# A hybrid encoder layer: the softplus of the next tile in the norm's place, and the last gate/up in parts of eight matmuls with tanh

## The chip, the cores and the metric

One Trainium2 chip runs the program on its 8 cores. Every core works through its own stream, so the cores share no data, and the time is the device time in microseconds (us) of the slowest core. Each core has five engines that run side by side: TensorE (PE; the load of its weights is PEld), VectorE (DVE), ScalarE (ACT), GpSimd (POOL), and SyncE (SP), which only issues DMAs here. TensorE writes to PSUM, eight banks of 128 x 512 float32; DVE and ACT read them out.

## The reference

```python
proj = jnp.einsum('bld,de->ble', x, w_in)
z, xbc, dt_raw, q, k, v = jnp.split(proj, in_proj_split_points(), axis=-1)
...
xbc = jax.nn.silu(conv)
...
dt = jax.nn.softplus(dt_raw.astype(f32) + dt_bias.astype(f32))
a = -jnp.exp(a_log.astype(f32))
y, new_ssm = ssd_scan(xs, dt, a, bm.reshape(bsz, seq, SSM_GROUPS, D_STATE),
                      cm.reshape(bsz, seq, SSM_GROUPS, D_STATE), ssm_state.astype(f32))
y = y + d_skip.astype(f32)[:, None] * xs
y = gated_rms_norm(y.reshape(bsz, seq, SSM_WIDTH), z, ssm_norm_w)
...
mixed = jnp.concatenate([y.astype(x.dtype), o.astype(x.dtype)], axis=-1)
out = jnp.einsum('ble,ed->bld', mixed, w_out)
...
return jnp.einsum('blf,fd->bld', jax.nn.silu(g) * u, w_down)
...
h = layer_norm(DEEPNORM_ALPHA * x + mix, ln1_g, ln1_b)
y = layer_norm(DEEPNORM_ALPHA * h + swiglu(h, w_gate, w_up, w_down), ln2_g, ln2_b)
```

The conv ahead of this is causal, over 4 frames; `o` is attention over the own chunk and a window of 128 frames. A core computes one stream of 4096 frames and 64 frames of a second, running stream (the sample). In the scan, the sums of dt * a within blocks (`cum`, and all differences of them, `seg`) are turned into decays by exp. swiglu is silu(gate) * up, and the down projection of that.

## The kernel before

The frames are cut into 8 tiles of 512; the sample is tile 0 and rides with tile 1. Weights are cut into 42 pieces of 0.5 MB (bf16) and pass through a ring of 7 slots. In tile 1 POOL loads them from float32 with a cast, and SP writes them back to HBM (`keep`); later tiles read these copies.

The whole program is one list, `ORDER`, of items `(stage, tile, index)`. Each engine's program walks the list and emits what it has to do for an item, so the list sets the order on every engine; semaphores do the rest. For a tile t the list holds

- the projections of t: q, k, v, dt, the conv input (`x`) and z, mixed with the end of the first norm of tile t-1 (`sm` its means on PE, `sv` its roots on ACT by Ln and Exp, `n1` its eight chunks);
- gate/up of tile t-1 (`gu`, 11 items of 4 chains of 8 matmuls, 128x512 each; banks in rotation, `rot["gu"] % 8`), mixed with the conv of t (`cv`, `cs`) and the second norm of t-2 (`n2`, `n3`);
- the mixer of t, four blocks of 128 frames, mixed with the down projection of t-1 (`dn`, 32 items of 5 or 6 matmuls). A block has the scores (`sc`, two items; exp on ACT), the transposes (`fa`), the segment sums (`L` on DVE, then `seg` on PE, exp on ACT, `MT` on DVE), attention times values (`pv`), the scan's output and state (`ya`, `st`), the gated norm (`bb` squares on ACT and the root on POOL, `gn` on ACT), the transposes of the result (`mt`) and the output projection (`oa`), and `os`, its sums for the first norm.

`before_stage` says how many items of `dn` stand ahead of each mixer stage. The mixer's stages claim PSUM in pairs of banks, three pairs in rotation (`two`); `dn` alternates between banks 0 and 1.

dt is worked out at the head of the mixer: `dta` is Exp and Ln on ACT (line 1200, 1203), then three small steps on DVE (1480 to 1489); `dtb` is two small matmuls (915, 916), two DVE steps (1497, 1499) and an Exp (1207). `L` (1507) waits for dt * a.

The last tile has no later tile behind it. So that its mixer (1373.5 to 1460.6 us in the profile) has dense work in it, ten gate/up columns of tile 7 (12 to 21) are kept out of `gu` as items `gv`: each is 8 matmuls of gate in bank 0 and 8 of up in bank 1 (line 1052), Silu on ACT (1354), one product on DVE (1687). Two stand ahead of the mixer and one ahead of each `gn` and `mt`. The down projection of tile 7 follows. The last tile's own gate/up and down (`dh`) close the program.

At the start, POOL issues the loads of 7 pieces, then that of the dt weights `wdt`, then more pieces (line 685, 698); PE's dt matmuls (905) wait for `wdt`.

## Time and profile before

| what | us |
|---|---|
| median of 3 runs | 1643.54 (1641.7 to 1644.04) |
| the profiled execution | 1642.13 |
| its span, slowest core | 1639.4 (the cores: 1627.5 to 1639.4) |
| PE busy | 1505.7 (92%) |
| DVE busy | 945.1 (58%) |
| ACT busy | 707.1 (43%) |
| POOL busy | 506.9 (31%) |
| mean granted clock of TensorE | 0.976 to 0.98 |

A term that is worked out from the trace is a difference to the profiled execution, 1642.13 us; the median lies 1.4 us above that. TensorE's matmuls are pipelined: a chain of 128x512 matmuls moves on by about 0.22 us each, although a record shows 0.38. A bracket behind a row of a timeline gives the idle time ahead of it and what ended that. A clock of 1.00 is 2.4 GHz and 0.5 is 1.2 GHz.

### The profile page before, as it was taken

Reading aid. Unit: us, or ns where it says so; the run is one execution under the profiler, and the core shown is the slowest. Engines: PE = TensorE matmul, PEld = TensorE weight load, DVE = VectorE, ACT = ScalarE, POOL = GpSimd, SP = SyncE. Lnnn points to the kernel's source line nnn. Section 1 sums busy time; section 2 is a strip of 40 time slices with the busy share of each in tenths; the row PEclk is TensorE's granted clock in tenths of the full one; section 3 lists DMA queues with packets and bytes.
Section 4 is the critical chain, followed back from the end, with each engine's and each line's share of the span. In section 5 each row is a group of like instructions: output and inputs, shape, how many; then the busy total and the mean of one; then the engine's idle time right before and its main releaser. Section 6 shows DMA issues by size and latency. Waiting matters only on the chain.

```text
span 1639.4 us, 32156 instructions; the slowest of 8 cores (1627.5 to 1639.4 us)
## 1 busy us (share of the span) xinstructions
PE 1505.7 (92%) x10858; PEld 851.3 (52%) x11025; DVE 945.1 (58%) x1369; ACT 707.1 (43%) x1210; POOL 506.9 (31%) x518
## 2 busy tenths in 40 slices
PE   5667899899999999999999999999999998799995
PEld 3445554566445654465445654466445654454464
DVE  4667444566727666476727666476727666644225
ACT  3434433444524444344524454345524454534314
POOL 1432101251603433052603432052603432124502
PEclk9888899999999999999999999999999998999998
DMA  9998479734762266423762266424762345324543
GB/s 190 241 161 138 116 175 202 203 104 142 219 212 78 92 174 206 159 78 117 219 216 80 91 180 206 154 79 125 224 205 79 103 147 167 104 78 148 205 155 103
DMA packets 71517, 249.04 MB, mean 152 GB/s; under 512 B 9264, under 2 KB 11600, under 8 KB 70896
## 3 DMA queue, kind: packets, MB, share of 16 engines
q1 hardware_dynamic: 57792, 200.80, 38.5%
q0 software_dynamic: 13280, 45.66, 15.1%
q8 instruction: 94, 1.54, 0.4%
q14 instruction: 63, 0.52, 0.1%
q10 hardware_dynamic: 288, 0.52, 0.1%
HBM read 244.39 MB, written 39.87 MB: 173 GB/s over the span
## 4 chain that ended last, share of the span: by engine, by line
PE 76%; DVE 9%; DMA 6%; issue 5%; ACT 2%; POOL 1%; SPq 0%; DVEq 0%; ACTq 0%; POOLq 0%
PE bank L1067 34%; PE bank L1095 14%; PE bank L1019 7%; PE bank L875 6%; DMA sb_slot<-wp 2%; DMA sb_wdt<-w_dt 2%; PE bank L865 2%; PE bank L1108 1%; PE bank L1052 1%; DVE sb_hb L1625 1%; DMA sb_hb<-x 1%; DVE sb_hb L1621 1%; PE bank L946 1%; PE bank L931 1%; PE bank L935 1%
## 5 line engine op out<-in xcount | busy, mean ns | idle before, releaser
L1067 PE MATMUL bank<-sb_hT,sb_slot 128*128 128x512 bf16 x2594 | 573.4, 380 | 13.5 <-ACT sb_uz L1145 5.6
L1067 PEld LDWEIGHTS bank<-sb_hT,sb_slot 128*128 128x128 bf16 x2656 | 259.4, 98 | 322.2 <-issue 15.2
L1647 DVE TENSOR_TENSOR sb_act<-sb_sgf,bank 128x512 bf16<-128x512 f32 x166 | 112.1, 685 | 300.2 <-PE bank L1067 292.3
L1095 PE MATMUL bank<-sb_act,sb_slot 128*128 128x512 bf16 x1178 | 276.4, 380 | 4.7 <-DVE sb_act L1647 1.2
L1364 ACT ACTIVATE sb_sgf<-bank 128x512 f32<-128x512 f32 x166 | 98.5, 595 | 304.1 <-PE bank L1067 303.9
L1469 DVE SCALAR_TENSOR_TENSOR sb_F<-sb_pre,sb_cf,sb_F 128x512 f32<-128x512 bf16 x192 | 195.3, 1023 | 19.0 <-ACT sb_F L1188 5.3
L1095 PEld LDWEIGHTS bank<-sb_act,sb_slot 128*128 128x128 bf16 x1232 | 117.6, 98 | 134.5 <-issue 8.5
L875 PE MATMUL bank<-sb_xT,sb_slot 128*128 128x512 bf16 x677 | 153.2, 382 | 6.4 <-ACT sb_xT L1130 4.2
L745 POOL TENSOR_SCALAR sb_rms<-sb_rss 128x2 f32<-128x2 f32 x33 | 7.2, 218 | 458.0 <-ACT sb_gn L1255 457.9
L1019 PE MATMUL bank<-sb_mix,sb_wout 128*128 128x128 bf16 x2112 | 126.8, 222 | 4.6 <-ACT sb_mix L1266 2.4
L1019 PEld LDWEIGHTS bank<-sb_mix,sb_wout 128*128 128x128 bf16 x2112 | 123.4, 100 | 13.9 <-issue 9.1
L675 POOL TENSOR_TENSOR sb_sq<-sb_sq 128x512 f32<-128x512 f32 (+1 forms) x68 | 71.2, 1047 | 142.7 <-ACT sb_sq L1278 136.8
L875 PEld LDWEIGHTS bank<-sb_xT,sb_slot 128*128 128x128 bf16 x704 | 68.0, 98 | 87.0 <-issue 10.0
L675 POOL TENSOR_TENSOR sb_run<-sb_run,sb_sq 128x512 f32<-128x512 f32 (+1 forms) x54 | 69.9, 1295 | 78.3 <-ACT sb_sq L1323 67.8
L787 POOL TENSOR_TENSOR sb_hb<-sb_hb,sb_run 128x512 f32<-128x512 f32 (+1 forms) x59 | 83.6, 1416 | 14.6 <-ACT sb_run L1338 14.2
L789 POOL TENSOR_TENSOR sb_hb<-sb_hb,sb_run 128x512 f32<-128x512 f32 (+1 forms) x59 | 81.5, 1381 | 8.5
L1595 DVE SCALAR_TENSOR_TENSOR sb_hb<-sb_hb,bank 128x1024 f32<-128x1024 f32 x32 | 39.1, 1221 | 68.8 <-PE bank L1019 65.9
L1297 ACT ACTIVATE sb_hT<-sb_hb,sb_cf 128x512 bf16<-128x512 f32 x64 | 46.1, 722 | 53.9 <-DVE sb_hb L1625 53.9
L1311 ACT ACTIVATE sb_sq<-sb_hb 128x512 f32<-128x512 f32 x49 | 30.9, 630 | 79.9 <-DVE sb_hb L1658 44.8
L1658 DVE SCALAR_TENSOR_TENSOR sb_hb<-bank,sb_ab,sb_hb 128x512 f32<-128x512 f32 x56 | 41.7, 745 | 40.2 <-PE bank L1095 40.2
L1607 DVE TENSOR_REDUCE sb_ss<-sb_hb 128x128 fp32r<-128x1024 f32 x32 | 62.8, 1962 | 0.8
L685 POOL DMA_DIRECT2D sb_slot<-wp x29 | 16.0, 555 | 151.8 <-PE bank L1079 77.8
(268 smaller groups left out, 2108.8 us busy)
## 6 DMA issues: line engine op xcount, KB each, us to landing
sb_slot<-wscr SPq DMA_DIRECT2D x311, 512.0 KB, 4.3
sb_hb<-x SPq DMA_DIRECT2D x32, 512.0 KB, 7.7
sb_slot<-wp POOLq DMA_DIRECT2D x29, 512.0 KB, 11.3
wscr<-sb_slot SPq DMA_DIRECT2D x29, 512.0 KB, 8.0
y<-sb_hb POOLq DMA_DIRECT2D x28, 512.0 KB, 3.9
sb_xT<-x POOLq DMA_DIRECT2D x28, 256.0 KB, 7.5
wscr<-wp POOLq DMA_DIRECT2D x13, 512.0 KB, 17.0
sb_hb<-w_out SPq DMA_DIRECT2D x1, 2048.0 KB, 27.3
```

The costliest lines, as they stand in the source:

```text
L675: e.tensor_tensor(out=dst, in0=a, in1=b, op=ALU.add).then_inc(mine, 1)
L787: e.tensor_tensor(out=y, in0=y, in1=mean2[:, hs], op=ALU.subtract).then_inc(pool_n2, 1)
L789: e.tensor_tensor(out=y, in0=y, in1=rstd2[:, hs], op=ALU.mult).then_inc(pool_n2, 1)
L875: m = e.matmul(pt[:, 0:T], sl[:, kc, cols(cc)], xT[:, kc, :] if t else xT_s[:, kc, :], start=kc == 0, stop=kc == 7)
L1019: m = e.matmul(pair(k)[:, cols(c)], wout[:, kc, cols(c)], mix[par][:, kc, :], start=kc == 0, stop=kc == 7)
L1067: m = e.matmul(pt, sl[:, kc, cols(jj)], hT[:, kc, :], start=kc == 0, stop=kc == 7)
L1095: m = e.matmul(pt, slot_f[slot_of(t, w)][:, k, :], act_b[:, f, :], start=f == 0, stop=f == 21)
L1297: e.activation(out=hT[:, i, :], in_=hb[t % 2][:, i, :], func=AF.Identity, bias=cf[:, B1C + i:B1C + i + 1], scale=1.0 / ALPHA).then_inc(act ...
L1364: e.activation(out=sg[jj], in_=bank(BK[("gu", t, j, 0)]), func=AF.Silu).then_inc(EV[("gu", t, j, 0)][0], 1)
L1469: e.scalar_tensor_tensor(out=acc[a][:, 0:T], in0=pre_of(t)[:, i, k:k + T], scalar=cf[:, CW + i * 4 + k:CW + i * 4 + k + 1], in1=acc[a][:, ...
L1607: e.tensor_reduce(out=(ss1[:, 0, cols(i)] if t else ss_s[:, 0, :]).bitcast(F32R), in_=src.rearrange("p c l -> p l c"), axis=AX.X, op=ALU.a ...
L1647: e.tensor_tensor(out=act_b[:, j, :], in0=sg[jj], in1=bank(BK[("gu", t, j, 1)]), op=ALU.mult).then_inc(EV[("gu", t, j, 1)][0], 1)
```

## The change

From tile 2 on, `dta` (Exp and Ln on ACT) stands right behind `sv`, the norm's roots. Its DVE steps are an item of their own, `dtm`, behind the last z. `dtb` (the two matmuls and DVE's two steps) stands behind the first `gu` and takes one bank from gate/up's rotation instead of a pair. The Exp of `cum` is an item `dte` behind the first `sc`. `L` of block 0 stands ahead of the mixer, and `seg` and `fa` of block 0 ahead of the first `dn`. The table `before` places `dn` by stage and block. The same steps of tile 1 keep their order.

In the last mixer, gate (`gg`) and up (`gv`) are items of 8 matmuls of their own, 20 in all, spread over all blocks until `ya` of block 3. Silu becomes tanh: ACT writes tanh(g/2), DVE adds 1 and multiplies by the gate bank, and a second step multiplies by 0.5 and the up bank. So bank 0 is emptied twice, and DVE has two steps in place of one.

`wdt` is loaded ahead of the first piece. The sample's rows `hbS` are 64 frames wide instead of 128, half of them unused before.

```diff
-        hbS = sb("hbS", [128, 8, 128])
+        hbS_all = sb("hbS", [128, 1024])
+        hbS = hbS_all[:, 0:512].rearrange("p (c l) -> p c l", c=8)
...
-            out += [("sm", u, 0), ("sv", u, 0)]
+            out += [("sm", u, 0), ("sv", u, 0), ("dta", t, 0)]
...
-            return out + [("z", t, 0), ("z", t, 1)]
+            return out + [("z", t, 0), ("z", t, 1), ("dtm", t, 0)]
...
                 gu.append(("gu", t - 1, i))
+                if i == 0 and t < NT:
+                    gu.append(("dtb", t, 0))
...
-            before_stage = {"dtb": 3, "ya": 1, "oa": 1, "pv": 1, "mt": 3}
+            before = {("sc", 1): 3, ("pv", 0): 3, ("ya", 0): 2, ("seg", 1): 2, ("pv", 1): 1, ("mt", 0): 3, ("ya", 1): 1,
+                      ("oa", 0): 1, ("pv", 2): 1, ("mt", 1): 3, ("ya", 2): 1, ("oa", 1): 1, ("pv", 3): 1, ("mt", 2): 3,
+                      ("ya", 3): 1, ("oa", 2): 1, ("mt", 3): 3}
...
-                first = main.pop([item[0] for item in main].index("sc"))
-                main = [first, ("dta", t, 0), ("dtb", t, 0)] + main
...
+                    ORDER.append(("L", t, 0))
+                    for item in (("L", t, 0), ("sc", t, 0), ("seg", t, 0)):
+                        main.remove(item)
+                    main = [("sc", t, 0), ("dte", t, 0), ("seg", t, 0)] + main
...
-                    left = [("gv", t - 1, j) for j in range(12, 22)]
+                    left = [(part, t - 1, j) for j in range(12, 22) for part in ("gg", "gv")]
...
-                        if item[0] in ("gn", "mt"):
-                            mixed.append(left.pop(0))
-                        mixed.append(item)
+                        n = (item[0] in ("pv", "mt", "ya") or item[0] == "sc" and item[2] % 2) + (
+                            item in (("pv", t, 0), ("seg", t, 1), ("pv", t, 1)))
+                        mixed += left[:n] + [item]
+                        left = left[n:]
...
+                    e.dma_start(out=wdt[:].rearrange("p k c -> p (k c)"), in_=w_dt_d[:, :]).then_inc(d_wdt, 16)
                     load_cast(0)
                     e.wait_ge(d_x[2], 16)
                     for n in range(1, RING):
                         load_cast(n)
-                    e.dma_start(out=wdt[:].rearrange("p k c -> p (k c)"), in_=w_dt_d[:, :]).then_inc(d_wdt, 16)
...
-                    k = two(("cum", t))
+                    if t == 1:
+                        k = two(("cum", t))
+                    else:
+                        k = claim([rot["gu"] % 8], ("cum", t))
+                        rot["gu"] += 1
...
-                elif st == "gv":
-                    for up in range(2):
+                elif st in ("gg", "gv"):
+                    up = int(st == "gv")
...
-                        pt = bank(claim([up], ("gu", t, i, up)))
+                    pt = bank(claim([up], ("gu", t, i, up), 2 - up))
...
-                elif st == "dtb":
+                elif st == "dte":
...
-                    e.activation(out=sg_late[i % 2], in_=bank(BK[("gu", t, i, 0)]), func=AF.Silu).then_inc(
+                    e.activation(out=sg_late[i % 2], in_=bank(BK[("gu", t, i, 0)]), func=AF.Tanh, scale=0.5).then_inc(
...
-                elif st == "dta":
-                    n, n_ = no("dta", t), nd(t)
+                elif st == "dtm":
+                    n, n_ = no("dtm", t), nd(t)
...
                 elif st == "gv":
+                    e.wait_ge(*ev_part(("gu", t, i, 0), 1))
+                    e.scalar_tensor_tensor(out=sg_late[i % 2], in0=sg_late[i % 2], scalar=1.0,
+                                           in1=bank(BK[("gu", t, i, 0)]), op0=ALU.add,
+                                           op1=ALU.mult).then_inc(EV[("gu", t, i, 0)][0], 1)
...
-                    e.tensor_tensor(out=act_b[:, i, :], in0=sg_late[i % 2], in1=bank(BK[("gu", t, i, 1)]),
-                                    op=ALU.mult).then_inc(EV[("gu", t, i, 1)][0], 1)
+                    e.scalar_tensor_tensor(out=act_b[:, i, :], in0=sg_late[i % 2], scalar=0.5,
+                                           in1=bank(BK[("gu", t, i, 1)]), op0=ALU.mult,
+                                           op1=ALU.mult).then_inc(EV[("gu", t, i, 1)][0], 1)
```

TensorE, end of tile 5's gate/up and head of tile 6's mixer. In the names, L931 with L935 is `sc`, L1095 is `dn`, L915 and L916 are `dtb`, L956 to L960 are `fa`. Before:

```order
L1067 MATMUL bank<-sb_hT,sb_slot 128x512 x352
L931 MATMUL bank<-sb_uq,sb_kT 128x512
L935 MATMUL bank<-sb_cb 128x512
L931 MATMUL bank<-sb_uq,sb_kT 128x512
L935 MATMUL bank<-sb_cb 128x512
L1095 MATMUL bank<-sb_act,sb_slot 128x512 x17
L915 MATMUL bank<-sb_dtA,sb_cf 128x32
L916 MATMUL bank<-sb_dtA,sb_cf 128x32
L1095 MATMUL bank<-sb_act,sb_slot 128x512 x11
L956 MATMUL bank<-sb_cb,sb_up 128x128 x4
L958 MATMUL bank<-sb_cb,sb_up 128x128 x2
L960 MATMUL bank<-sb_up 128x128 x2
```

The same place after. All lines lie 8 further down: L939 with L943 is `sc`, L975 is `seg`, L964 to L968 are `fa`, L1103 is `dn`, L923 and L924 are `dtb`.

```order
L923 MATMUL bank<-sb_dtA,sb_cf 128x32
L924 MATMUL bank<-sb_dtA,sb_cf 128x32
L1075 MATMUL bank<-sb_hT,sb_slot 128x512 x320
L939 MATMUL bank<-sb_uq,sb_kT 128x512
L943 MATMUL bank<-sb_cb 128x512
L939 MATMUL bank<-sb_uq,sb_kT 128x512
L943 MATMUL bank<-sb_cb 128x512
L975 MATMUL bank<-sb_L,sb_mst_r 128x512 x2
L964 MATMUL bank<-sb_cb,sb_up 128x128 x4
L966 MATMUL bank<-sb_cb,sb_up 128x128 x2
L968 MATMUL bank<-sb_up 128x128 x2
L1103 MATMUL bank<-sb_act,sb_slot 128x512 x17
```

The dt matmuls moved up, 320 matmuls ahead of the mixer, and `seg` and `fa` now stand ahead of the first 17 matmuls of `dn`.

TensorE, head of the last mixer before (L1052 is the gate/up that was kept back):

```order
L1067 MATMUL bank<-sb_hT,sb_slot 128x512 x192
L1052 MATMUL bank<-sb_hT,sb_slot 128x512 x32
L931 MATMUL bank<-sb_uq,sb_kT 128x512
L935 MATMUL bank<-sb_cb 128x512
L931 MATMUL bank<-sb_uq,sb_kT 128x512
L935 MATMUL bank<-sb_cb 128x512
L915 MATMUL bank<-sb_dtA,sb_cf 128x32
L916 MATMUL bank<-sb_dtA,sb_cf 128x32
L956 MATMUL bank<-sb_cb,sb_up 128x128 x4
L958 MATMUL bank<-sb_cb,sb_up 128x128 x2
L960 MATMUL bank<-sb_up 128x128 x2
```

And after (L1060 is that gate/up, one item per 8 matmuls):

```order
L1060 MATMUL bank<-sb_hT,sb_slot 128x512 x16
L939 MATMUL bank<-sb_uq,sb_kT 128x512
L943 MATMUL bank<-sb_cb 128x512
L939 MATMUL bank<-sb_uq,sb_kT 128x512
L943 MATMUL bank<-sb_cb 128x512
L975 MATMUL bank<-sb_L,sb_mst_r 128x512 x2
L964 MATMUL bank<-sb_cb,sb_up 128x128 x4
L966 MATMUL bank<-sb_cb,sb_up 128x128 x2
L968 MATMUL bank<-sb_up 128x128 x2
L1060 MATMUL bank<-sb_hT,sb_slot 128x512 x8
```

The dense work no longer stands in a lump of 32; from here on one or two items of 8 stand between the stages, and none behind `ya` of block 3.

VectorE at the same place before: the product of L1687, the steps of dt (1480 to 1499), `L` (1507).

```order
L1687 TENSOR_TENSOR sb_act<-sb_hbS,bank 128x512 x2
L1480 SCALAR_TENSOR_TENSOR sb_dtall<-sb_dtpre,sb_dtl 128x32
L1488 NO_OP
L1489 TENSOR_TENSOR sb_dtA<-sb_dtall,sb_Ab 128x32
L1497 COPY sb_cumt<-bank 128x64
L1499 TENSOR_TENSOR sb_cumt<-bank,sb_cumt 128x32
L1502 NO_OP
L1507 TENSOR_TENSOR sb_L<-sb_cf,sb_dtA 128x1024
```

After: `L` (1515) first, then the two steps of a gate/up column (1694, 1699), the steps of `fa` (1524 to 1535).

```order
L1515 TENSOR_TENSOR sb_L<-sb_cf,sb_dtA 128x1024
L1694 SCALAR_TENSOR_TENSOR sb_hbS<-sb_hbS,bank 128x512
L1699 SCALAR_TENSOR_TENSOR sb_act<-sb_hbS,bank 128x512
L1524 TENSOR_TENSOR sb_cbm<-bank,sb_cf 128x256
L1529 TENSOR_TENSOR sb_xdt<-bank,sb_dtall 128x512
L1535 TENSOR_TENSOR sb_xT<-sb_xdt,sb_edt 128x512
L1694 SCALAR_TENSOR_TENSOR sb_hbS<-sb_hbS,bank 128x512
L1699 SCALAR_TENSOR_TENSOR sb_act<-sb_hbS,bank 128x512
```

A column of gate/up costs VectorE two steps now, and the steps of dt are gone from here.

## Rows read from the trace of the kernel before

**Rows 1.** Windows by stage: steady tile; last mixer's two parts. Busy (instructions) per engine.
```profile
core 6: us, PE busy (x) PEld busy (x) DVE busy (x) ACT busy (x) POOL busy (x), PEclk, DMA share, GB/s
1042.00:1225.00 183.00, 180.03 (x1236) 98.66 (x1256) 112.77 (x151) 83.11 (x139) 62.14 (x58) 1.00 0.48 149
1373.50:1381.30 7.80, 7.75 (x36) 3.43 (x35) 1.92 (x3) 1.19 (x2) 0.00 (x0) 1.00 0.61 200
1381.30:1460.60 79.30, 63.02 (x547) 38.58 (x554) 48.31 (x71) 42.26 (x68) 10.95 (x17) 0.91 0.25 81
```

**Rows 2.** TensorE waits, 488 to 1373 us, by releaser (total, times, longest).
```profile
PE bank L967 <- DVE sb_sgf L1549: 3.4, 5, 1.0
PE bank L975 <- DVE sb_pre L1536: 2.8, 5, 0.6
PE bank L1067 <- ACT sb_uz L1145: 2.3, 2, 1.3
PE bank L931 <- DVE sb_act L1647: 2.2, 2, 1.1
PE bank L1095 <- DVE sb_act L1647: 1.2, 3, 0.5
```

**Rows 3.** TensorE waits in the last mixer, 1373.5 to 1461 us.
```profile
PE bank L915 <- DVE sb_dtA L1489: 3.8, 1, 3.8
PE bank L931 <- ACT sb_xT L1219: 3.4, 2, 1.7
PE bank L946 <- DVE sb_hb L1595: 2.3, 2, 1.5
PE bank L1052 <- ACT sb_hbS L1354: 1.6, 3, 0.7
```

**Rows 4.** TensorE timeline, last mixer: start us, us, instruction, count, [idle before <- releaser].
```profile
1381.07 0.38 PE L935 MATMUL bank<-sb_cb 128*128 128x512 bf16 x1
...
1433.03 3.74 PE L1019 MATMUL bank<-sb_mix,sb_wout 128*128 128x128 bf16 x64
...
1452.48 6.85 PE L1052 MATMUL bank<-sb_hT,sb_slot 128*128 128x512 bf16 x31
```

**Rows 5.** ScalarE groups by line, last mixer: busy us, mean ns | idle before.
```profile
L1354 ACT ACTIVATE sb_hbS<-bank 128x512 f32<-128x512 f32 x10 | 6.0, 596 | 8.1 <-PE bank L1052 8.1
...
L1219 ACT ACT_TABLE_LOAD x3 | 3.8, 1283 | 2.0 <-PE bank L935 1.9
L1354 ACT ACT_TABLE_LOAD x3 | 3.8, 1283 | 2.8 <-PE bank L1052 2.8
```

**Rows 6.** VectorE timeline, start of the sixth tile's mixer.
```profile
1040.03 0.69 DVE L1647 TENSOR_TENSOR sb_act<-sb_sgf,bank 128x512 bf16<-128x512 f32 x1 [2.77 <-PE bank L1067]
...
1047.40 1.23 DVE L1507 TENSOR_TENSOR sb_L<-sb_cf,sb_dtA 128x1024 fp32r<-128x1024 f32 x1 [0.34 <-DVE sb_cumt L1499]
1048.54 0.75 DVE L1658 SCALAR_TENSOR_TENSOR sb_hb<-bank,sb_ab,sb_hb 128x512 f32<-128x512 f32 x1
```

**Rows 7.** TensorE timeline, end of the first mixer.
```profile
165.23 0.38 PE L1007 MATMUL bank<-sb_cb,sb_gn 128*128 128x128 bf16 x4 [3.53 <-ACT sb_gn L1260]
...
167.36 6.22 PE L1019 MATMUL bank<-sb_mix,sb_wout 128*128 128x128 bf16 x64 [1.52 <-ACT sb_mix L1266]
```

**Rows 8.** TensorE timeline, start.
```profile
52.23 0.99 PE L905 MATMUL bank<-sb_wdt,sb_xT 128*128 128x8 bf16 x32 [9.02 <-DMA sb_wdt<-w_dt]
...
69.63 3.62 PE L875 MATMUL bank<-sb_xT,sb_slot 128*128 128x512 bf16 x16
77.12 0.58 PE L933 MATMUL bank<-sb_act 128*128 128x512 bf16 x1 [3.88 <-ACT sb_uq L1153]
```

**Rows 9.** SyncE timeline: the last write-back of a landed projection piece.
```profile
66.28 0.32 SPq L617 DMA_DIRECT2D wscr<-sb_slot  x1
```

**Rows 10.** VectorE timeline, start.
```profile
48.38 0.67 DVE L1431 CAST sb_Vt<-bank 128x512 bf16<-128x512 f32 x1
53.55 0.20 DVE L1439 TENSOR_TENSOR sb_dtpre<-bank,sb_cf 128x40 f32<-128x40 f32 x1 [4.49 <-PE bank L905]
...
68.05 3.12 DVE L1469 SCALAR_TENSOR_TENSOR sb_F<-sb_pre,sb_cf,sb_F 128x512 f32<-128x512 bf16 x3
...
73.06 2.46 DVE L1469 SCALAR_TENSOR_TENSOR sb_F<-sb_pre,sb_cf,sb_F 128x512 f32<-128x512 bf16 x3
```

**Rows 11.** TensorE timeline, second tile's mixer.
```profile
316.07 0.58 PE L1007 MATMUL bank<-sb_cb,sb_gn 128*128 128x128 bf16 x4 [2.98 <-ACT sb_gn L1260]
```

More of the change, by code:

```diff
@@ L401, in build @@
                 end = ms[-1]
-                first = main.pop([item[0] for item in main].index("sc"))
-                main = [first, ("dta", t, 0), ("dtb", t, 0)] + main
                 last = [item for item in end if item[0] == "mt"]
+                if t == 1:
+                    first = main.pop([item[0] for item in main].index("sc"))
+                    main = [first, ("dta", t, 0), ("dtm", t, 0), ("dtb", t, 0), ("dte", t, 0)] + main
+                else:
[3 more added lines that the diff above has]
+                    main = [("sc", t, 0), ("dte", t, 0), ("seg", t, 0)] + main
                 queue = list(dn)
@@ L626, in load_x @@
                         d_x[c], 16)
-            e.dma_start(out=hbS[:, :, 0:64], in_=xs_d[:, :, :]).then_inc(d_xs, 16)
+            e.dma_start(out=hbS, in_=xs_d[:, :, :]).then_inc(d_xs, 16)
             load_x(1)
@@ L1299, in act_program @@
                     else:
-                        e.copy(out=hTs[:], in_=hbS[:, :, 0:64]).then_inc(act_hts, 1)
+                        e.copy(out=hTs[:], in_=hbS).then_inc(act_hts, 1)
                 elif st == "dn" and i % 4 == 3:
@@ L1512, in dve_program @@
                     if i == 0:
-                        e.wait_ge(act_edt, no("dtb", max(t, 1)))
+                        e.wait_ge(act_edt, no("dte", max(t, 1)))
                     k = BK[("fa", t, i)]
```

53 lines of the change are left out of this document (24 added, 29 removed).

## The prediction

> **What bounds the kernel now.** The windows by stage come first. In a steady tile TensorE is busy for 180.03 of 183.00 us at a granted clock of 1.00, and DVE, the next, for 112.77 [rows 1]. So there only TensorE's own waits can be won. In the last mixer it is busy for 63.02 of 79.30 us, at a clock of 0.91 (its head, 7.80 us of `sc` and dense work, is full). This is the loosest stage. Next, the waits of TensorE by releaser. Over the six tiles from 488 us they name, at the mixers' heads, `seg` and `ya` behind DVE (L967 3.4, L975 2.8) and the last products of gate/up (L931 2.2, L1095 1.2): 9.6 us in all [rows 2]. In the last mixer they name the steps of dt (3.8, once), ACT's evictions of the scores (3.4), the softmax bank behind DVE (2.3) and the gate bank behind Silu (1.6) [rows 3]. Last, the timeline of the start: 9.02 us of TensorE behind the load of `wdt` [rows 8].
>
> **The last mixer** (main term). Before it takes 7.80 + 79.30 = 87.1 us: idle 0.05 + 16.28; the low clock costs about (1 - 0.91) x 79.3 = 7.1; the rest, 87.1 - 16.3 - 7.1 = 63.7, is TensorE's work at full clock. As a cross-check, a gate/up column of 16 matmuls moves on in 3.45 us (6.85 for 31 with the pipeline's tail [rows 4]), ten are 34.5, and an `oa` is 3.74 [rows 4]. The work stays. What changes is the waits.
> - The steps of dt leave: the wait of 3.8 us goes, and with it the lump without dense work behind 1381.07 [rows 4], in which the clock fell. In place of two columns ahead of the mixer there is one part of 8 matmuls (1.7 us) between the stages everywhere. I take the waits of rows 3 on `xT` and `hb` and the low clock of this stretch as gone.
> - Tables: ACT loads a table six times (3 + 3, 1.28 us each [rows 5]), since Silu and Exp alternate. With tanh I expect one load, so 5 x 1.28 = 6.4 us of ACT go, each at a place where TensorE waited for scores or for the gate.
> - Bank 0 is emptied by two readers now, tanh (as Silu, 0.60 [rows 5]) and then a DVE step of about 0.7 (a product out of PSUM takes 0.69, a scalar-tensor-tensor 0.75 [rows 6]). Ten such steps add 7 us to DVE's 48.3. They stand in DVE's queue between the mixer's steps, and the next gate part waits for them. Laid out by hand in the order's sequence, four of the nine next parts wait: 0.2 + 0.8 + 1.0 + 1.25 = 3.3 us. The others have 3 us or more of mixer between the two.
> - The last part now stands ahead of `ya` 3. Between `st` 3 and `mt` 3 nothing is left, as in the first mixer, where `mt` waits 3.53 us for `gn` [rows 7]. Here a DVE step of a gate more stands ahead in the chain, so I take 4.2. Behind that wait the clock was low in the first mixer: 64 matmuls took 6.22 us, against 3.74 at full clock [rows 4, 7]. That is 2.5; I take 2, since `mt` and the next dense work share it.
> - POOL and DVE side by side: 1 us. At the start the conv steps of DVE take 3.12 us beside POOL's work and 2.46 without [rows 10], so such slowing exists; POOL is busy for 10.95 us here [rows 1].
>
> After: 63.7 + 3.3 + 4.2 + 2 + 1 = 74.2 us. Gain 87.1 - 74.2 = **12.9**; from 8 (half the cured waits come back) to 16.5 (no low clock, no contention, half the bank waits).
>
> Here the Trainium skill can be weighed. "ScalarE: Activation LUTs", What ACT_TABLE_LOAD costs, puts a switch at about 2.66 us, the load and a drain of about 1.38 behind it. The trace shows the load's 1.28 and ACT busy with the function right after it [rows 5]. By the page five loads less would be 13.3 us of ACT and not 6.4, and the last mixer could gain some 3 us more.
>
> **The start.** `wdt` lands ahead of the pieces, so the wait of 9.02 us goes, and DVE's 4.49 with it [rows 8, 10]. An upper bound of the gain is what moves DVE's conv chain earlier, 4.4 us. But the q pieces bound it from the other side: the last landed at 66.28 us (its write-back is issued then [rows 9]), its chains run at 69.63 and end at 73.25, and the first `sc` at 77.12 waits 3.88 for the cast of q [rows 8]. The loads' sum of bytes is the same, so this landing stays; only the dt matmuls and the casts ahead of it leave the way. What is late next is the q chain, and the conv steps that come earlier fall beside POOL's work at 3.12 instead of 2.46. I take **1.5**, from 0 to 4.4, nearer to nothing since the landing is the harder row.
>
> **Tile 2.** The head waits of its mixer and the new one are as in the steady tiles; its wait of 2.98 at `mt` [rows 11], which hangs on a slot and its write-back, stays. **0.7** (0 to 1.5).
>
> **Tiles 3 to 7.** dt's Exp and Ln (two ACT steps of 128x32, each below the 0.60 of a 128x512 one [rows 5]) stand behind the roots, and its DVE steps in gate/up, where DVE has 183 - 113 = 70 us of slack a tile: costed at nothing; were that cover gone, they would be at most 1.2 us a tile. The matmuls of `dtb` stay in number. New at the head: `seg` 0 waits for `L`, which stands on DVE behind the last product of gate/up. That product (0.69) starts about 0.2 us after gate/up's end, `L` takes 1.23 [rows 6], the semaphore 0.2: `seg` can start 2.2 us after gate/up's end, and the four matmuls of `sc` cover 0.87 (6.85 / 31 each [rows 4]). So 1.33 idle per tile, 6.65 in five, in place of the 9.6 of rows 2: **3.0**, from 0 (the waits of `ya` 0 come back behind `fa`) to 4. Queued behind `seg` on TensorE are `fa` and three `dn`, which ask nothing of dt and could have filled the hole. In gate/up the banks shift by one per tile because of `dtb`; the wait of the z bank (2.3 in two tiles, 1.3 the longest [rows 2]) moves to other tiles at the same price: 0, within 1 either way.
>
> **One wait more.** The projection `so` of tile 8 stands in banks 2 and 3, and the first chain of the gate/up behind it claims bank 2 now: it waits for DVE's copy, about **+1.2** (0 to 2); the row nearest is the z bank's 1.3 [rows 2].
>
> **Sum.** -12.9 - 1.5 - 0.7 - 3.0 + 1.2 = -16.9. The profiled execution goes from 1642.13 to 1625.2, and the median, 1.4 above it, to 1626.6.
>
> **Rivals.**
> - The start pays in full, as DVE's conv chain and not the q piece sets it (for: DVE's stall of 4.49 lies in that chain [rows 10]; against: TensorE still stands 3.88 us for q [rows 8]). 2.9 more: 1623.7.
> - The last mixer gains half. DVE has 48.3 + 7.5 = 56 us in 74, and its steps come in bunches behind TensorE's stages; if each gate part waits for it, the stage ends at about 80.5. 1626.6 + 6.4 = 1633.0.
> - The tables go on alternating, if the set chosen at Exp hasn't tanh in it. 17 loads x 1.28 = 22 us of ACT, twice to three times the 6 of before; about 8 in the chain of scores or gate give back 10 us: 1636.6. "ScalarE: Activation LUTs", Table sets, has exp and tanh in one set, and ln with exp in another that it names for these; "ScalarE activation tables: per-element evaluation and per-set limits", Table sets in the compiler and the runtime, lets the longest run decide. By both the mixer's run of Exp and tanh takes one set. No row of before shows tanh.
> - Slower: a gate part waits for bank 0 behind DVE's whole queue, and the `sc`, `seg` and `pv` queued behind it on TensorE come late with it, which keeps DVE late. There are nine such waits. Slower than before from (3.3 + 16.9) / 9 = 2.2 us on average. Four steps of DVE of 0.7 (2.8 us) would do it: 3.3 us on average would give 1626.6 + 26 = 1653; a little beyond the point, 1646.
> - It does nothing: the waits change names only. 1643.
>
> **How the numbers follow.** Forecast 0.55, full start 0.13, half of the last mixer 0.14, tables 0.10, slower 0.05, nothing 0.03. About 0.2% (3.3 us) is what a measurement of this kernel can tell from no change. Faster by more than that is all but the last two, 0.92; within 0.03; slower 0.05. The low end takes the full start and the last mixer's 16.5: 1626.6 - 2.9 - 3.6 - 2 = 1618. The high end takes the half gain and the tables' case: 1637. Left out is 0.05 + 0.03, and the tails of the forecast.
>
> **What would show it.** Right: no wait at the dt matmuls of the start and a first `sc` at about 75.6 us; a wait of about 1.3 at `seg` 0 in each tile; the last mixer in 71 to 77 us from its last ordinary gate/up column to the first `dn` of tile 7, with one table load; a wait of about 4 us at `mt` 3 and a lower clock behind it; 1.2 us at the first gate/up of tile 8. Wrong: gate parts that wait longer than 1.3 us for DVE, more table loads, or new waits in the steady tiles for dt.

## The result and the profile after

| kernel | median us | ratio to before, 95% interval | mean over cores and runs, us |
|---|---|---|---|
| before | 1643.1 | | 1635.8 |
| changed | 1636.75 | 0.9955 [0.9943, 0.9968] | 1626.6 |

The change wins 0.45% (7.4 us by the ratio) where 16.9 us were forecast. The right sign, and less than half of the size. One of the changed kernel's five executions had a low clock on one die; such executions count in neither the ratios nor the means, nor in the medians of the experiments below, and without it the changed kernel's median is 1635.6 us. The last column is the mean of the eight cores' spans, over 4 executions of the changed kernel and 9 of before. It falls by 9.2 us. This mean differs too from one execution to the next (1624.2 to 1628.1 in the four of the changed kernel; two later sets of before have 1634.9 and 1635.1), so a difference of about 1 us on the mean core says nothing. The lengths of stages, below, come from one profiled execution of each kernel, as the mean of its eight cores.

The trace holds all eight cores. The starts of TensorE's stages in it give the length of each stretch; the mean over the cores is this (a tile's mixer goes from its first scores to the next projection, and the tail ends with TensorE's last matmul, some 14 us ahead of the end of the span):

| stretch, us | before | changed | difference | forecast |
|---|---|---|---|---|
| start to head of tile 2's mixer | 283.4 | 284.5 | +1.1 | -1.5 |
| tile 2's mixer | 83.4 | 87.7 | +4.3 | -0.7 |
| from there to the mixer of tile 3 | 114.5 | 116.8 | +2.3 | with the next |
| tiles 3 to 7, to gate/up of tile 7 | 844.9 | 839.5 | -5.4 | -3.0 |
| on to the last tile's gate/up | 172.1 | 157.6 | -14.5 | -11.7 |
| tail | 122.2 | 125.3 | +3.1 | 0 |
| sum | 1620.5 | 1611.6 | -8.9 | -16.9 |

The standard deviation between the eight cores is 2.4 to 3.9 us in the first two stretches, up to 0.6 in the third, 0.1 in tiles 3 to 7, 1 to 2 in the fifth and at most 1 in the tail. In the fifth row the forecast is -12.9 for the last mixer and +1.2 for `so`.

**The last mixer.** Windows of the changed kernel, the steady tile and the stretch that answers to the 87.1 us of [rows 1] (from the parts ahead of the mixer to the first `dn` of tile 7):

```profile
core 4: us, PE busy (x) PEld busy (x) DVE busy (x) ACT busy (x) POOL busy (x), PEclk, DMA share, GB/s
1048.50:1231.50 183.00, 179.22 (x1237) 98.90 (x1256) 112.83 (x152) 83.24 (x138) 61.45 (x58) 1.00 0.47 150
...
1379.30:1450.70 71.40, 64.43 (x578) 39.70 (x585) 55.01 (x79) 34.82 (x63) 11.52 (x15) 0.99 0.37 119
```

87.1 us became 71.4, at a clock of 0.99 where it was 0.91. DVE is busy for 55.0 us instead of 50.2, ACT for 34.8 instead of 43.5 (before: both parts of [rows 1]). TensorE's waits in it:

```profile
PE bank L1015 <- ACT sb_gn L1268: 3.8, 1, 3.8
PE bank L1060 <- DVE sb_hbS L1694: 2.4, 3, 1.0
PE bank L1103 <- issue: 0.2, 1, 0.2
```

The four waits of [rows 3] are gone. What came is what was forecast: `mt` 3 behind `gn` (3.8), and the gate's bank behind DVE's step (2.4). ACT's table loads, by line, are one (L1227, before 3 + 3 [rows 5]):

```profile
L1362 ACT ACTIVATE sb_hbS<-bank 128x512 f32<-128x512 f32 x10 | 6.0, 601 | 7.8 <-PE bank L1060 7.7
...
L1227 ACT ACT_TABLE_LOAD x1 | 1.3, 1283 | 1.9 <-PE bank L943 1.9
```

**Tile 2's mixer.** The waits by releaser, 287.2 to 380.0 us, of the same core:

```profile
PE bank L1123 <- DVE sb_hb L1666: 7.4, 5, 2.9
PE bank L1015 <- ACT sb_gn L1268: 5.9, 1, 5.9
PE bank L975 <- DVE sb_L L1515: 1.4, 1, 1.4
```

L1123 is `dns`, the down projection of the sample, which exists in this tile alone. It waits for DVE's step that empties the bank of a `dn` chunk: 7.3 us on the mean of the cores, 2.4 before. All bracketed waits of this mixer together grew from 8.2 to 11.8 us. The 5.9 for `gn` is the highest of the eight cores; on the mean it is 2.1, and 2.3 before. The timeline of DVE ahead of the longest of them, and TensorE's `dns`:

```profile
350.13 1.21 DVE L1544 TENSOR_TENSOR sb_pre<-sb_pre,sb_cbm 128x1024 bf16<-128x1024 f32 x1
351.26 1.93 DVE L1615 TENSOR_REDUCE sb_ss<-sb_hb 128x128 fp32r<-128x1024 f32 x1
353.10 0.76 DVE L1666 SCALAR_TENSOR_TENSOR sb_hb<-bank,sb_ab,sb_hb 128x512 f32<-128x512 f32 x1
```

```profile
348.61 2.54 PE L1103 MATMUL bank<-sb_act,sb_slot 128*128 128x512 bf16 x11
354.00 1.33 PE L1123 MATMUL bank<-sb_act_s,sb_slot 128*128 128x64 bf16 x22 [2.85 <-DVE sb_hb L1666]
```

In the new placing `MT` (1.21) and the sums of `os` (1.93) stand on DVE ahead of the short step (0.76) that TensorE needs at once. Behind the wait the 22 small matmuls take 1.33 us, where at another of these items they take 0.80: the granted clock is 0.50 in this stretch (354.00 to 355.30 us).

**Start.** The dt matmuls no longer wait (9.02 us before), but the transposes behind them do, 4.97 us, for DVE's step on dt:

```profile
44.80 0.95 PE L909 MATMUL bank<-sb_wdt,sb_xT 128*128 128x8 bf16 x32
...
51.08 1.09 PE L860 MATMUL bank<-sb_cf,sb_sbuf_s 128*128 128x128 f32 x4 [4.97 <-DVE sb_dtpre L1447]
...
68.41 3.62 PE L879 MATMUL bank<-sb_xT,sb_slot 128*128 128x512 bf16 x16
76.12 0.59 PE L941 MATMUL bank<-sb_act 128*128 128x512 bf16 x1 [4.09 <-ACT sb_uq L1161]
```

The last q chain starts 1.2 us earlier than in [rows 8] (another core), and the first scores wait for q as before. On the mean of the cores they start at 74.9 us, 1.6 earlier than before.

**Steady tiles and tail.** TensorE's waits of tiles 3 to 7, and then those of the tail:

```profile
PE bank L975 <- DVE sb_L L1515: 4.5, 3, 1.5
PE bank L939 <- DVE sb_act L1655: 2.2, 2, 1.1
PE bank L964 <- ACT sb_mix L1274: 1.9, 5, 0.7
PE bank L939 <- ACT sb_hT L1227: 1.6, 5, 0.3
PE bank L1027 <- issue: 1.1, 5, 0.2
```

```profile
PE bank L1046 <- DVE sb_ss L1690: 3.6, 1, 3.6
PE bank L1075 <- DVE sb_sq L1710: 2.1, 1, 2.1
PE bank L1116 <- DVE sb_hb L1672: 1.3, 2, 1.0
PE bank L1075 <- DVE sb_sbuf_s L1575: 1.3, 1, 1.3
```

`seg` 0 waits 1.5 us for `L` in three tiles; in the other two the scores have already waited 1.1 for the last product, as they did before (L931 of [rows 2]). The waits of `seg`, `ya` and `dn` of [rows 2] (3.4, 2.8, 1.2) are gone, but those for `mix`, for `hT` and ahead of the output projection are new or longer. In sum the bracketed waits of these tiles rose, from 12.7 to 13.7 us, while the time fell by 5.4; the last section has the rest. The wait of 1.3 for the copy of `so` was forecast, the one of 2.1 (for `tv` of tile 7) was not.

### The profile page after: what moved, and what is told of

The parts are those of the page before. It is cut to its first block, busy times and chain, and to the rows that moved or that the text cites. A ratio compares the mean times of both kernels' runs of the same rounds, so it can differ in the third digit from the quotient of the medians.

```text
span 1634.5 us, 32169 instructions; the slowest of 8 cores (1620.1 to 1634.5 us)
## 1 busy us (share of the span) xinstructions
PE 1504.2 (92%) x10863; PEld 852.9 (52%) x11025; DVE 943.2 (58%) x1379; ACT 702.1 (43%) x1205; POOL 505.1 (31%) x518
## 4 chain that ended last, share of the span: by engine, by line
PE 80%; DVE 7%; issue 5%; DMA 4%; ACT 3%; POOL 0%; DVEq 0%; ACTq 0%; SPq 0%; POOLq 0%
PE bank L1075 34%; PE bank L1103 13%; PE bank L879 8%; PE bank L1027 7%; PE bank L869 3%; DMA sb_slot<-wp 2%; PE bank L1060 2%; PE bank L1116 1%; DMA wscr<-sb_slot 1%; PE bank L939 1%; PE bank L943 1%; PE bank L975 1%; PE bank L954 1%; DMA sb_hb<-x 1%; PE bank L887 1%
## 5 line engine op out<-in xcount | busy, mean ns | idle before, releaser
L1103 PE MATMUL bank<-sb_act,sb_slot 128*128 128x512 bf16 x1179 | 278.1, 382 | 3.0 <-issue 0.4
L1103 PEld LDWEIGHTS bank<-sb_act,sb_slot 128*128 128x128 bf16 x1232 | 119.3, 99 | 132.5 <-issue 4.6
L1027 PEld LDWEIGHTS bank<-sb_mix,sb_wout 128*128 128x128 bf16 x2112 | 122.4, 99 | 14.1 <-issue 9.1
L879 PEld LDWEIGHTS bank<-sb_xT,sb_slot 128*128 128x128 bf16 x704 | 68.2, 99 | 83.5 <-issue 6.8
L679 POOL TENSOR_TENSOR sb_run<-sb_hb 128x512 f32<-128x512 f32 x7 | 8.9, 1268 | 276.5 <-DVE sb_hb L1666 276.5
L679 POOL TENSOR_TENSOR sb_run<-sb_run,sb_sq 128x512 f32<-128x512 f32 (+1 forms) x54 | 63.3, 1171 | 76.7 <-ACT sb_sq L1331 67.6
L1603 DVE SCALAR_TENSOR_TENSOR sb_hb<-sb_hb,bank 128x1024 f32<-128x1024 f32 x32 | 39.1, 1221 | 62.4 <-PE bank L1027 62.4
L1227 ACT ACTIVATE sb_hT<-bank 128x1024 bf16<-128x1024 f32 x56 | 57.5, 1026 | 31.7 <-PE bank L943 31.5
```

Source lines behind the costliest of these rows:

```text
L679: e.tensor_tensor(out=dst, in0=a, in1=b, op=ALU.add).then_inc(mine, 1)
L879: m = e.matmul(pt[:, 0:T], sl[:, kc, cols(cc)], xT[:, kc, :] if t else xT_s[:, kc, :], start=kc == 0, stop=kc == 7)
L1027: m = e.matmul(pair(k)[:, cols(c)], wout[:, kc, cols(c)], mix[par][:, kc, :], start=kc == 0, stop=kc == 7)
L1103: m = e.matmul(pt, slot_f[slot_of(t, w)][:, k, :], act_b[:, f, :], start=f == 0, stop=f == 21)
L1227: e.activation(out=PT_of(t, g).rearrange("p a b -> p (a b)"), in_=pair(k), func=AF.Exp, scale=0.125).then_inc(EV[("sc", t, i)][0], 1)
```

## The experiments

The theory after the comparison: the steps of the forecast hold in the last mixer, and three places were mispriced: `dns` in tile 2, the rotation of pairs at the end, and the start, where the transfers take the gain back. The rival was that the gain is eaten by chains of waits that take each other's place, so that no single place owns it. Every kernel is the changed one with an edit, except where said, and each ratio is to the kernel before, run beside it. The last column is the mean of the eight cores' spans in us.

| run | median us | ratio, 95% interval | mean core |
|---|---|---|---|
| wdt in the old place | 1632.6 | 0.9938 [0.992, 0.9956] | 1626.8 |
| dns two items later | 1630.7 | 0.9933 [0.9908, 0.9958] | 1623.8 |
| bank of dtb kept | 1634.4 | 0.9953 [0.9934, 0.9971] | 1628.3 |
| two parts ahead of mt 3 | 1633.7 | 0.9944 [0.9928, 0.996] | 1627.4 |
| Silu instead of tanh | 1640.3 | 0.9988 [0.9977, 1.0] | 1632.2 |
| before + last mixer | 1635.1 | 0.9963 [0.9949, 0.9976] | 1627.7 |
| pairs moved on by one | 1630.3 | 0.9934 [0.9921, 0.9947] | 1624.3 |
| L early | 1625.6 | 0.9904 [0.9891, 0.9917] | 1619.8 |
| tile 2 placed as before | 1630.4 | 0.9932 [0.9915, 0.9949] | 1623.6 |
| four corrections | 1614.4 | 0.9835 [0.9821, 0.985] | 1609.0 |
| these, wdt in the old place | 1615.2 | 0.9839 [0.9821, 0.9856] | 1609.2 |
| these, one part ahead of mt 3 | 1621.3 | 0.9898 [0.9866, 0.9929] | 1615.1 |

### The load of wdt in its old place

```diff
-                    e.dma_start(out=wdt[:].rearrange("p k c -> p (k c)"), in_=w_dt_d[:, :]).then_inc(d_wdt, 16)
                     load_cast(0)
                     e.wait_ge(d_x[2], 16)
                     for n in range(1, RING):
                         load_cast(n)
+                    e.dma_start(out=wdt[:].rearrange("p k c -> p (k c)"), in_=w_dt_d[:, :]).then_inc(d_wdt, 16)
```

> The changed kernel with the load of wdt back in its old place, behind the first seven pieces. My theory: the early wdt wins 1.5 us at the head of the first mixer (mean of the eight cores, first scores at 75.2 instead of 77.1 us), and nothing of the lost 2.2 us in the first mixer hangs on it. Then this kernel is 1.5 us slower than the changed one: 1638.3 us, with the first scores at about 77 us and the first mixer (from its first scores with line 939 to the first projection behind it) at 89.8 us on the mean of the cores as in the changed kernel. Rival: the early load disturbs the order of the pieces' loads and write-backs, and this is what the first mixer loses. Then the first mixer falls back to 87.6 us and the kernel is as fast as the changed one or up to 1 us faster: 1636.

The theory's 1.5 us loss did not come: the mean core is the same (1626.8 to 1626.6). The first scores start at 76.8 us, and the first mixer is about 1.8 us shorter (88.0). So the time comes out as the rival had it; why the first mixer is longer with the early load, this run does not show. Over all profiles, ten with the early and four with the late load, the first mixer's head stands at 85.4 and 87.7 us (standard error 0.1), and that of tile 2 at 284.7 and 285.0 (0.2 and 0.7). The early load wins 2.3 us at the first, and at tile 2 the 0.3 that is left lies within the error.

### dns later, and the old placing in tile 2

```diff
-                    dn.insert(dn.index(("dn", 1, min(4 * c + 4, 31))) + 1, ("dns", 1, c))
+                    dn.insert(dn.index(("dn", 1, min(4 * c + 6, 31))) + 1, ("dns", 1, c))
```

> The changed kernel with the sample's down items dns each two dn items later in tile 2. My theory: dns takes the bank of the chunk that ended one dn item before, and in the new placing VectorE reaches that chunk's step only behind MT and the sums of os, so TensorE waits 7.3 us in eight waits (2.4 before) and runs the next matmuls at a low clock. With 10 more matmuls between, each wait shrinks by up to 2.2 us: the waits at dns fall from 7.3 to below 2.5 us, tile 2's mixer from 87.7 to about 83 us on the mean of the cores, the kernel by 4 to 5 us, to 1632.5. Rival: tile 2 is bound by the transfers of slots and write-backs, and the wait only changes its name: then waits on line 1015 or on slots come in its place, the mixer stays within 1 us of 87.7 and the kernel at 1636.5.

The waits at `dns` fell to 1.0 us, but a new one of 3.0 came at the next chunk, which claims the bank that `dns` now holds until later:

```profile
PE bank L1103 <- DVE sb_hbS L1705: 3.0, 1, 3.0
...
PE bank L1123 <- DVE sb_hb L1666: 1.0, 1, 1.0
```

Tile 2's mixer took 85.0 us, between the theory's 83 and the rival's 87.7, and the mean core won 2.8 us. As a check from the other side, the old placing of `dn` in this tile alone:

```diff
                     n = before.get((item[0], item[2]), 0) if item[1] == t else 0
+                    if t == 2:
+                        n = {"ya": 1, "oa": 1, "pv": 1, "mt": 3}.get(item[0], 0)
+                        n = {("sc", 2, 1): 5, ("st", 2, 0): 2}.get(item, n)
```

> The changed kernel with the old placing of dn in tile 2's mixer alone (one dn item ahead of each ya, oa, pv, three ahead of mt, five ahead of the second scores, two behind seg 1). My theory: the new placing brings the sample's dns behind dn chunks that VectorE has not read yet, and this costs the 4 us by which tile 2's mixer grew; with the old placing the waits at dns fall from 7.3 to about 2.4 us and the mixer from 87.4 to 84 us or less, the kernel by 3.5 us to 1632. Rival: the growth comes from L and seg at the head and from the pair that dtb takes no more, and stays with the old placing: 1635.

```profile
PE bank L1126 <- DVE sb_hb L1669: 2.4, 3, 1.1
```

2.4 us at `dns` (L1126 here), as expected, and the mixer took 83.1 us, 4.6 less than in the changed kernel; tile 2's gate/up behind it gave about 1 back (79.0 for 77.7). The six kernels with the new placing and `L` as in the changed one (the changed one among them) took 86.0 to 87.7 us in this mixer, the three with the old placing 83.1 to 83.6, so the placing costs about 3.7 us. The rival falls: the growth is the placing's, and not that of `L` or of the pairs, which stand here as in the changed kernel.

### The bank of dtb, and the rotation of pairs

```diff
-                        k = claim([rot["gu"] % 8], ("cum", t))
-                        rot["gu"] += 1
+                        k = claim([(rot["gu"] + 3) % 8], ("cum", t))
```

> The changed kernel with the bank of dtb taken out of gate/up's rotation without moving the rotation on (the bank that comes four chains later). My theory: the shift of the banks by one per tile makes the two new waits in front of the last gate/up (1.3 us for the copy of so, 2.1 us for VectorE's step of line 1710) and moves the waits for the bank of z. Without the shift both go, and the waits for z stand at the tiles of before (tiles 4 and 8, 1.0 and 1.3 us): the stretch of the last gate/up and down falls from 125.3 to 122.5 us, the last mixer by 1.3; the kernel by 3.5 us, to 1633.2. Rival: the two waits come from the order of VectorE's work at the end and not from the bank: both stay, 1636.5.

The rival was right that the tail's waits stay, though not, as the next run shows, on why. Both waits stayed (1.3 and 2.1), and a third came in front of `tm` (1.1); the tail grew to 128.2 us. The waits for z did move as expected: the projections of tile 3 fell from 39.1 to 36.8, tiles 3 to 7 grew from 839.5 to 841.7. So the banks of gate/up own the waits for z, and not those of the tail. `dtb` had also stopped taking a pair, which shifts the rotation of pairs:

```diff
                 rot["pair"] += 1
+                rot["pair"] += int(key == ("so", LAST))
```

> The changed kernel with the rotation of pairs of banks moved on by one ahead of so of the last tile, so that so takes banks 4 and 5 as in the kernel before, and tm of tile 7 another pair. My theory: since dtb takes no pair any more, the rotation of pairs stands elsewhere at the end, and both new waits at the last gate/up (1.3 us for the copy of so, 2.1 us for the step of line 1710) come from this. Both go: the last mixer's stretch falls from 157.6 to 156.3, the tail from 125.3 to 122.2 us (as in the kernel before), the kernel by 4 us, to 1631.5. Rival: the waits come from the order of VectorE's work and stay: 1635.5.

Both waits went, and one of 1.0 us came at `tm`, whose pair gate/up had just used. The stretch ahead fell to 156.3, the tail to 123.7 us; 2.3 us on the mean core. The theory holds, less the 1.0.

```profile
PE bank L1047 <- DVE sb_ss L1691: 3.6, 1, 3.6
PE bank L1117 <- DVE sb_hb L1673: 1.3, 2, 1.0
...
PE bank L1053 <- DVE sb_act L1656: 1.0, 1, 1.0
```

### Silu instead of tanh

```diff
-                    e.activation(out=sg_late[i % 2], in_=bank(BK[("gu", t, i, 0)]), func=AF.Tanh, scale=0.5).then_inc(
+                    e.activation(out=sg_late[i % 2], in_=bank(BK[("gu", t, i, 0)]), func=AF.Silu).then_inc(
```

with one product on DVE, as in the kernel before.

> The changed kernel with Silu in place of tanh in the last mixer (ACT writes silu of the gate, one product on VectorE; the parts of 8 matmuls stay where they are). My theory: in this placing every part lies between others of the mixer, so the table of ACT is loaded about 17 times instead of once, 1.28 us each, about 20 us more of ACT in 75, and half of it delays the decays and scores that TensorE waits for: the last mixer (with the last ordinary gate/up ahead of it, to the first gate/up of the last tile) goes from 157.6 to about 167 us, the kernel to 1645. Rival: ACT has slack enough (it is busy for about 38 of 75 us) and hides the loads; bank 0 is then read once and earlier, which saves the 2.3 us of waits for VectorE: 155.5 us, the kernel at 1634.

```profile
L1227 ACT ACT_TABLE_LOAD x8 | 10.3, 1283 | 2.5 <-PE bank L943 2.4
L1362 ACT ACT_TABLE_LOAD x8 | 10.3, 1283 | 1.5 <-PE bank L1060 1.4
```

16 loads, 20.6 us of ACT, and a stretch of 164.5 us, between the theory's 167 and the rival's 155.5: tanh is worth 6.9 us here. That is the net of two things, since the wait for DVE's step on bank 0 (2.3) went with tanh. 15 loads more cost TensorE 0.46 us each net, and an estimate without that relief is (6.9 + 2.3) / 15 = 0.6, about half of a load's 1.28.

### The last mixer alone

The kernel before with the parts `gg` and `gv` in the new places and with tanh; dt, `L`, `dn`, `wdt` and the banks as before. The edit is the part of the change's diff that concerns `gg` and `gv`.

> The kernel before with only the change of the last mixer: gate and up as parts of 8 matmuls in the new places, tanh on ACT, two steps on VectorE; dt's steps, L, the order of dn, wdt and all banks as before. My theory: the last mixer carries 14.5 of the gain of the changed kernel, and two or three of them belong to the steps of dt that stand elsewhere; so the stretch from the last ordinary gate/up to the first gate/up of the last tile falls from 172.1 to about 161 us, all stretches ahead of it and behind it stay as they are (83.4 for tile 2's mixer, 844.9 for tiles 3 to 7, 122.2 for the tail), and the kernel is at 1643 - 11 = 1632: faster than the changed kernel. Rival: the parts help only because dt's steps left the mixer's head; then the wait of 3.8 us there and the low clock behind it stay and the stretch is at 166 us or more, the kernel at 1637.

```profile
PE bank L1008 <- ACT sb_gn L1261: 3.8, 1, 3.8
PE bank L916 <- DVE sb_dtA L1490: 3.8, 1, 3.8
PE bank L1053 <- DVE sb_hbS L1687: 2.2, 3, 1.0
```

Between the two: the wait for dt (3.8) stayed, the stretch took 163.4 us. The other stretches from tile 2's mixer on are those of before (83.6, 844.9, 122.4). So of the 14.5 us of this stretch 8.7 are the parts with tanh and 5.8 net the rest of the change (7.1 less the 1.3 at `so`): the wait for dt (3.8), one of 1.1 for the bank of z, and the low clock behind them, as the mean granted clock of the stretch is 0.966 here and 0.990 in the changed kernel. And this one part brings as much as the whole change: 0.9963 [0.9949, 0.9976] beside 0.9955 [0.9943, 0.9968]. The rest of the change comes to 1.1 us on the mean core in sum, which is within the spread of that mean.

### Cover ahead of mt 3

```diff
-                            item in (("pv", t, 0), ("seg", t, 1), ("pv", t, 1)))
+                            item in (("pv", t, 0),))
```

> The changed kernel with two of the twenty gate/up parts of the last mixer kept until behind st of block 3, ahead of mt 3 (the second part ahead of seg 1 and of pv 1 is gone). My theory: they cover 3.5 of the 3.8 us that TensorE waits at mt 3 for gn, and their old places have cover enough: waits in the last mixer fall from 7.4 to about 4.5 us, the low clock behind the wait goes too (about 1 us); the kernel wins 3 to 4 us: 1633. Rival: where the parts were taken away the wait for the decays or for VectorE's softmax bank comes back (in the kernel before those were 1.0 and 3.0 us), and the gain is below 1 us: 1636.

The rival was right: no gain on the mean core (+0.8), waits of 7.2 us where 7.4 were (with the one at `so`). `mt` waits less (2.5), but `st` waits for DVE (0.8) and the first `dn` for the last product of the parts (1.2). With one part instead of two (the second one ahead of `pv` 1 is gone), on top of the four corrections below:

> The same four corrections (wdt early), and one of the twenty parts of gate/up kept until behind st 3 (taken from ahead of pv 1). My theory: it covers 1.7 of the 3.8 us ahead of mt 3, and at pv 1 one part is cover enough, so the last mixer wins 1 to 1.5 us. Rival: as with two parts, what is won at mt 3 comes back at other places: no gain.

```profile
PE bank L1066 <- DVE sb_hbS L1702: 6.8, 5, 3.0
PE bank L1021 <- ACT sb_gn L1276: 1.8, 1, 1.8
```

Both expectations fall: the stretch grew by 5.7 us over the kernel with the four corrections, to 163.5. The wait at `mt` halved, but those for the gate's bank (L1066) grew from 2.3 to 6.8 us, the longest 3.0. In the whole stretch the bracketed waits rose by 3.8 us, and the mean granted clock fell from 0.989 to 0.979. Moving one part shifts `gg` and `gv` against the stages; that a gate part now meets DVE in its longest bunches is the likely reason, read from the order and not tested by itself. This is the mechanism of the prediction's slower rival, at 0.76 us on average for nine parts.

### L early

```diff
             for i in whole:
+                if i == whole[-1] and t < NT:
+                    gu.append(("L", t, 0))
                 gu.append(("gu", t - 1, i))
...
-                    ORDER.append(("L", t, 0))
```

> The changed kernel with L of block 0 one gate/up item earlier, ahead of the last two columns instead of behind them. My theory: seg 0 waits 1.5 us in each tile (1.4 in tile 2) because L starts only behind VectorE's product for the last column. Earlier, L falls in a gap of VectorE of 2.8 us, the waits of line 975 go in tiles 2 to 7, and nothing else was waiting behind them but fa: tiles 3 to 7 fall from 839.5 to about 834 us, tile 2's mixer by 1.4, the kernel by 6 us, to 1629.5. Rival: the bank of the next stages is late next (the scores wait 1.1 us for the last product in one tile of two as it is, fa and pv for ACT), the wait only changes its name, and the gain is below 2 us: 1634.

Tiles 3 to 7 took 833.3 us, 6.2 less than in the changed kernel; the waits for `L` are gone and nothing came in their place:

```profile
PE bank L940 <- DVE sb_act L1656: 2.2, 2, 1.1
PE bank L965 <- ACT sb_mix L1275: 2.0, 5, 0.7
PE bank L940 <- ACT sb_hT L1228: 1.5, 5, 0.3
```

The mean core won 6.8 us. The rival falls.

### Four corrections together

`L` early, the pairs moved on at `so`, `dns` one item later (4 * c + 5), and the banks chosen:

```diff
+                    elif t > 2:
+                        k = claim([(rot["gu"] + 3) % 8], ("cum", t))
...
+                    if i == 0 and t > 2:
+                        rot["pair"] = 0 if t == LAST else 2
...
+                    if i == 0 and t > 1:
+                        rot["gu"] = 3 if t == LAST else 4
```

The second stands at the scores, the third at `gu`.

> The changed kernel with four corrections together: L of block 0 ahead of the last gate/up item; so of the last tile in banks 4 and 5; each tile's gate/up starts at bank 4 (3 in the last), dtb takes the bank three further on without moving the rotation, and the first scores of a mixer take a pair that gate/up has just not used; dns one dn item later. My theory: the waits add up, each in its own place: 6.2 for L in tiles 3 to 7 (measured alone), 2.0 for the banks of z and scores there, 3.5 for the z bank and the low clock behind it ahead of and in tile 2's gate/up, 3 for so and tm, 3 for tile 2's mixer. From 1635.5 to 1618. Rival: as in the run with the bank of dtb kept, a wait that is taken away comes back at the next stage behind it; then only L's gain and the one for so and tm stay: 1626.5.

1614.4 us, 0.9835 [0.9821, 0.985]: faster than both kernels, and over 3 us better than the theory. The gains add: tile 2's mixer 83.5, tiles 3 to 7 830.9, tail 122.6 us. One part of the corrections missed: the wait of 1.3 for the copy of `so` is still there, and the stretch ahead of the tail stays at 157.8. The banks were not chosen in a run by themselves; beyond `L`, they take 2.4 us out of tiles 3 to 7 and 1.9 out of the stretch ahead of them. The waits that are left in tiles 3 to 7:

```profile
PE bank L970 <- ACT sb_mix L1282: 2.0, 5, 0.7
PE bank L945 <- ACT sb_hT L1235: 1.6, 5, 0.4
PE bank L1033 <- issue: 1.0, 5, 0.2
PE bank L881 <- DVE sb_hb L1674: 1.0, 1, 1.0
```

And with `wdt` in its old place:

> The same four corrections, and the load of wdt in its old place behind the first seven pieces. My theory: the early load moves the first scores 2.5 us forward but the transfers, which fill this stretch, give it back in the first mixer and gate/up, so that nothing of it is left at the head of tile 2's mixer: the mean core within 1 us of the run with the same corrections and the early load. Rival: it is worth its 1.5 to 2.5 us when the later stages wait less: 2 us slower.

0.9839 beside 0.9835, the mean core 1609.2 beside 1609.0. The early load is worth nothing here either; the theory holds.

## Why the prediction was wrong, step by step

- **What bounds the kernel**: right. In the steady tile TensorE is still busy for 179.22 of 183 us and DVE for 112.83, and what moved the time were TensorE's waits and the low clock behind some of them.
- **The last mixer**, -12.9: the mechanism was right, the size too small. 87.1 us became 71.4, -15.7. By its terms: bank waits 2.4 (3.3 forecast), `mt` 3 3.8 (4.2), low clock (2) 0.7 in the stretch, an estimate from 1 - 0.99 of 71.4, and 1.2 more in the six `dn` matmuls behind it, which take 2.63 us where they take 1.46 at full clock. The term for POOL beside DVE (1) is not seen by itself; the terms add up to 70.6 with the work of 63.7, 0.8 less than measured. One table load, as forecast.
- **The start**, -1.5: failed as a gain. The bound was seen (the pieces' landing), yet 1.5 us were credited to the end. The head of the first mixer moved by 2.3 us, that of tile 2 by 0.3. In the first mixer TensorE waits longer (21.9 against 20.4 us on the mean of the cores in the two profiles), at `gn` and at `seg` above all. The transfers, whose share is 90% or more in the first three slices of the profile's page (123 us), in both kernels, are a likely cause; no run separated them, and it stays open.
- **Tile 2**, -0.7: this is the step that failed most. It reads "the head waits of its mixer and the new one are as in the steady tiles". Its mixer grew by 4.3 us: the waits at `dns` by 4.9 (2.4 to 7.3), while the rest of its bracketed waits fell by 1.3. It has eight `dns` items, each of which needs at once the bank of a chunk that has just ended, and which the steady tiles, whose next claim of that bank comes four items later, lack. The diff moved all `dn` around them; the prediction priced only the head. The run with the old placing gave 4.6 us back (3.7 on the mean of all traces). The head by itself won little: the waits there of 0.6 and 0.8 for `seg` and `ya` gave way to one of 1.4 for `L`.
- **Tiles 3 to 7**, -3.0: -5.4 there and +2.3 ahead of them, -3.1 together. That the number fits is luck. The forecast let 6.65 us of waits for `L` take the place of the 9.6 of [rows 2]. Of these 9.6 only 7.4 went, as the scores still wait 2.2 for the last product. `L` took 4.5 (1.5 in three tiles, for the 1.33 forecast), and other waits of 3.9 came, so the bracketed waits rose by 1.0. The gain is in waits too short for a bracket, at the joints of `dn`, which the forecast did not have (last section). That the moved z wait is neutral was wrong in detail: at tile 2's gate/up it is 2.2 us, where the kernel before waits 1.8 for another step, and behind it the granted clock is 0.82 (419.30 to 427.60 us; 31 matmuls in 8.30 us for 6.85).
- **One wait more**, +1.2: 1.3 measured, but incomplete. The same shift put `tm` of tile 7 where the next gate/up chain claims its bank: 2.1 us more, 3.1 with what hangs on it. The prediction looked at `so` alone; the runs show that both waits come from the rotation of pairs, of which `dtb` no longer takes one (with the banks of gate/up kept they stayed, with the pairs moved on by one they went).
- **Sum**: +5.0 in tile 2, +2.6 at the start, +3.1 in the tail, -2.8 in the last mixer: 7.9 of the 8.0 us that are missing in the two traces. Some 2 us more are missing in the ratio, since the time of an execution stood 9.0 us above the mean of the cores' spans, and 7.1 before; in the experiments this distance is 5.3 to 8.7 us, so it is not shown to be the change's.
- **Rivals**: half of the last mixer did not happen, nor did the full gain at the start, nor did alternating tables (one load of tanh with Exp). The Trainium skill, "ScalarE: Activation LUTs", Table sets: the hidden batching unit, puts exp and tanh in one set, and the trace agrees: one load in the last mixer, 16 with Silu. The price for a switch in the Trainium skill, "ScalarE: Activation LUTs", What ACT_TABLE_LOAD costs, is 2.66 us, the load and a drain; the traces do not show the second part, as ACT's next step starts 1.29 us after the start of each load of the last mixer, before and after. Nor is it what TensorE paid: 15 loads made 6.9 us net, 0.46 each. That most of them fall in idle time of ACT, which is busy for 34.8 of 71.4 us without them, is the likely reason. The slower rival did not happen either, but its mechanism showed in the run with one part ahead of `mt` 3.
- **The chances**: faster by more than 3.3 us had 0.92, and came. The range, 1618 to 1637, held 1636.75 by a hair, and by luck: its high end was made of the half gain in the last mixer and of alternating tables, neither of which happened. No case had losses at places that the prediction had called unchanged.

## What to carry to other kernels

Where a table of placings changes, go through every item that the list holds, the rare ones of one tile above all, and ask of each: which bank does it claim, who empties it, and what stands ahead of that step in the other engine's queue now. An operation that stops taking a buffer out of a rotation shifts all that come after; at the ends of a program, where the pattern breaks, this shows. And where one engine's step makes what another waits for, its place in the list belongs one item earlier than where it is just in time: `L` one item earlier was worth 6.8 us, three quarters of what the whole change won.
